# A repeated expert pass with 96 places and stationary weights in strips of 64 columns

**Profile.** One profiled execution on the slowest core, in us unless ns is written; L12 is line 12 of the kernel. 1 busy time (PEld: TensorE's weight loads), 2 busy tenths in 40 slices (PEclk: granted clock), 3 DMA queues, 4 the chain that ended last, 5 costly groups with the idle time before them and its releaser, 6 DMA issues.

```text
span 1936.8 us, 30815 instructions
## 1 busy us (share of the span) xinstructions
PE 1844.6 (95%) x13550; PEld 1422.1 (73%) x13550; DVE 561.2 (29%) x1326; ACT 234.5 (12%) x495; POOL 11.7 (1%) x24
## 2 busy tenths in 40 slices
PE   6998899999999999899979999999999999999996
PEld 4876688878888887788867666766666766788753
DVE  1345431289960334433341000001110000200103
ACT  0121121020000222212031000000000000000001
POOL 0000000000000000000000000000000000000000
PEclk9999999999999999999989999999999999999998
DMA  9434434268854342113209999999999999988793
GB/s 389 162 109 159 173 109 154 109 242 308 322 213 152 119 144 88 48 46 109 89 1 407 420 421 421 421 421 420 420 420 421 421 421 420 402 311 302 273 422 153
DMA packets 73734, 511.40 MB, mean 264 GB/s; under 512 B 9346, under 2 KB 10818, under 8 KB 12036
## 3 DMA queue, kind: packets, MB, share of 16 engines
q1 hardware_dynamic: 72964, 508.82, 66.4%
q0 software_dynamic: 640, 0.66, 0.1%
HBM read 507.74 MB, written 1.70 MB: 263 GB/s over the span
## 4 chain that ended last, share of the span: by engine, by line
PE 53%; DMA 8%; DVE 1%; SPq 1%; ACT 1%; issue 0%; ACTq 0%; DVEq 0%
PE bank L626 22%; PE bank L1197 9%; DMA area<-in_moe 8%; PE bank L1211 7%; PE bank L1221 5%; PE bank L1010 3%; PE bank L1232 1%; PE bank L1049 1%; SPq L539 1%; PE bank L850 1%; PE bank L810 0%; PE bank L834 0%; PE bank L840 0%; ACT xT L1429 0%; PE bank L990 0%
## 5 line engine op out<-in xcount | busy, mean ns | idle before, releaser
L626 PE MATMUL bank<-hT,area 128*128 128x256 f32 (+1 forms) x2080 | 461.9, 382 | 2.4 <-DVE hT L1640 2.1
L626 PEld LDWEIGHTS bank<-hT,area 128*128 128x128 f32 (+1 forms) x2080 | 391.7, 190 | 64.9 <-issue 7.1
L626 PEld LDWEIGHTS bank<-mixer,area 128*128 128x128 f32 x2688 | 308.6, 192 | 19.9 <-issue 19.9
L626 PE MATMUL bank<-mixer,area 128*128 128x128 f32 x2688 | 311.3, 275 | 1.0 <-ACT mixer L1592 1.0
L1635 DVE TENSOR_TENSOR hT<-hT,bank 128x256 f32<-128x256 f32 x154 | 64.8, 421 | 718.9 <-ACT hT L1568 578.9
L1197 PE MATMUL bank<-area,mixer 128*64 128x256 f32 x2240 | 252.9, 380 | 8.8 <-DMA area<-in_moe 8.7
L1197 PEld LDWEIGHTS bank<-area,mixer 128*64 128x64 f32 x2240 | 163.6, 137 | 102.5 <-issue 34.4
L1211 PE MATMUL bank<-area,hT 128*128 128x512 f32 x336 | 153.8, 601 | 0.0
L1221 PE MATMUL bank<-area,hT 128*64 128x512 f32 x560 | 127.7, 598 | 2.9 <-DMA area<-in_moe 2.4
L1211 PEld LDWEIGHTS bank<-area,hT 128*128 128x128 f32 x336 | 60.5, 190 | 71.5 <-issue 71.5
L1221 PEld LDWEIGHTS bank<-area,hT 128*64 128x64 f32 x560 | 38.1, 136 | 67.4 <-issue 61.7
(11 more groups left out here) (309 smaller groups left out, 1332.2 us busy)
## 6 DMA issues: line engine op xcount, KB each, us to landing
area<-in_moe SPq DMA_DIRECT2D x336, 1024.0 KB, 25.8
area<-in_mix SPq DMA_DIRECT2D x62, 1024.0 KB, 4.9
area<-in_ada SPq DMA_DIRECT2D x48, 1024.0 KB, 6.1
area<-in_dense SPq DMA_DIRECT2D x33, 1024.0 KB, 7.2
cst<-in_cst SPq DMA_DIRECT2D x1, 2185.5 KB, 19.8
xT<-in_xT SPq DMA_DIRECT2D x1, 1024.0 KB, 16.1
out_yT<-xT SPq DMA_DIRECT2D x4, 256.0 KB, 2.5
mixer<-in_wbB SPq DMA_DIRECT2D x2, 256.0 KB
```

The source lines that it names most:

```text
L626: last = mm(out, a, b, start=(n == 0), stop=(n == len(pairs) - 1), **kw)
```

**Starting point.**

- median of 3 runs: 1938.69 us (1935.96 to 1938.88)
- profiled execution, its own time: 1938.63 us
- profiled execution, span: 1936.8 us
- TensorE matmul busy: 1844.6 us (95%)
- VectorE busy: 561.2 us (29%)
- ScalarE busy: 234.5 us (12%)
- weight tiles of the experts (1 MB each): 336
- HBM read: 507.74 MB, mean 263 GB/s

**Task.**

```python
def _moe_ffn(h, P, i):
    B, T, D = h.shape                       # 256 tokens in all, D = 1024
    xt = h.reshape(B * T, D)
    logits = (xt @ P['moe_router'][i]).astype(F32)
    top_v, top_i = lax.top_k(logits, TOP_K)                 # two of eight
    w = jax.nn.softmax(top_v, axis=-1)
    gates = jnp.sum(w[..., None] * jax.nn.one_hot(top_i, N_EXPERTS, dtype=F32), axis=1)
    out = jnp.zeros_like(xt)
    for e in range(N_EXPERTS):
        y = (jax.nn.silu(xt @ P['moe_w_gate'][i, e]) * (xt @ P['moe_w_up'][i, e])) @ P['moe_w_down'][i, e]
        out = out + gates[:, e:e + 1] * y                   # hidden width 3584
    return out.reshape(B, T, D)
```

**Patch.** The places of expert 2 and of each spill pass go from 128 to 96. In the looped pass the gate and up weights are loaded in strips of 64 columns (two per block of 128, writing the two halves of the partitions), and 96 gathered tokens stream through each. Copies, sigmoids, products, the down weights and the add-back are cut to 96 places. An expert among the first two may spill twice, at 128 and at 224 tokens; the loop's tables get room for ten possible spills, of which five can occur together, and a constant of 100 columns ranks them.

```diff
 MOE_RING = 14
-CAP = [P] * 3 + [P // 2] * 5
-OVER = 4
+LW = 96
+CAP = [P] * 2 + [LW] + [P // 2] * 5
+SPILL = [(r, CAP[r]) for r in range(NE)] + [(r, P + LW) for r in range(2)]
+NSP = len(SPILL)
+OVER = 5
...
+    add("sooner", np.broadcast_to((np.arange(NSP)[None, :] < np.arange(NSP)[:, None]).reshape(-1), (P, NSP * NSP)))
...
+                def loop_strips(out, x, tile, done):
+
+                    for h in range(2):
+                        for c in range(KC):
+                            for half in range(2):
+                                a = P * h + H * half
+                                last = mm(out[HALVES[half], P * h:P * h + LW], m8(tile)[:, c, a:a + H], x[:, c, 0:LW],
+                                          start=(c == 0), stop=(c == KC - 1))
+                    last.then_inc(done, 1)
...
-                def down_wide(first_bank, par, tile, first, final, done):
+                def down_wide(first_bank, par, tile, first, final, done, n=P):
 
                     for c in range(2):
                         for h in range(2):
-                            last = mm(bank[first_bank + h][:, :], mhid[par][:, P * c:P * c + P],
+                            last = mm(bank[first_bank + h][0:n, :], mhid[par][:, P * c:P * c + n],
                                       m2(tile)[:, c, 512 * h:512 * h + 512],
...
                     for half in range(2):
-                        last = gather_half(sel[0], half, 6 + half)
+                        last = gather_half(sel[0], half, 6 + half, LW)
...
-                            one_strip(bank[(i + 1) % 2][:, 0:TW], xg[0], wait_loop_tile(i + 1, 0, j), used_sem(0))
+                            loop_strips(bank[(i + 1) % 2][:, 0:TW], xg[0], wait_loop_tile(i + 1, 0, j), used_sem(0))
                         if i + 1 < N:
-                            one_strip(bank[(i + 1) % 2][:, TW:2 * TW], xg[0], wait_loop_tile(i + 1, 1, j), used_sem(1))
+                            loop_strips(bank[(i + 1) % 2][:, TW:2 * TW], xg[0], wait_loop_tile(i + 1, 1, j), used_sem(1))
                         if i >= 0:
                             pe.wait_ge(sem("moe_loop_hid"), j * N + (i + 1))
-                            down_wide(4, i % 2, wait_loop_tile(i, 2, j), i == 0, i == N - 1, used_sem(2))
+                            down_wide(4, i % 2, wait_loop_tile(i, 2, j), i == 0, i == N - 1, used_sem(2), LW)
...
-                        last = af(xg[0][:, 4 * half:4 * half + 4, :], bk(6 + half, 4, P), ACT.Copy)
+                        last = af(xg[0][:, 4 * half:4 * half + 4, 0:LW], bk(6 + half, 4, P)[:, :, 0:LW], ACT.Copy)
...
-                v.tensor_scalar(crowded[:, 0:3], sorted_key[:, 0:3], float(NE * P), None, ALU.is_gt)
-                v.tensor_scalar(crowded[:, 3:], sorted_key[:, 3:], float(NE * P // 2), None, ALU.is_gt)
...
+                for lo, hi, cap in ((0, 2, P), (2, 3, LW), (3, NE, P // 2)):
+                    v.tensor_scalar(crowded[:, lo:hi], sorted_key[:, lo:hi], float(NE * cap), None, ALU.is_gt)
+                    v.tensor_scalar(excess[:, :, lo:hi], ptab[:, :, lo:hi], -float(cap), None, ALU.add)
+                v.tensor_scalar(crowded[:, NE:], sorted_key[:, 0:2], float(NE * (P + LW)), None, ALU.is_gt)
...
                         dve.wait_ge(sem("moe_loop_sig"), j * N + (i + 1))
-                        mul(msig[par], msig[par], bank[par][:, 0:TW]).then_inc(sem("moe_loop_step"), 1)
+                        gate, up = (bk(par, 4, P)[:, a:a + 2, 0:LW] for a in (0, 2))
+                        soft, out = (shaped(t[par], (2, P))[:, :, 0:LW] for t in (msig, mhid))
+                        mul(soft, soft, gate).then_inc(sem("moe_loop_step"), 1)
```

More of the change, by code:

```diff
@@ L290, in build_program @@
         ptab, gtab, ploop, gloop = cut(2, NE), cut(2, NE), cut(2, 1 + OVER), cut(2, 1 + OVER)
-        first3, onehot, evf = cut(1), cut(OVER, NE), cut(1 + OVER)
+        onehot, evf = cut(OVER, NSP), cut(1 + OVER)
         cut = carver(cst, CST["mask0"][0], CST["tri0"][0])
         lg, top8, idxf, gts, pick2, member, slotno = (cut(2, NE) for _ in range(7))
-        gap, key, sorted_key, orderf, crowded = cut(2, 2), cut(NE), cut(NE), cut(NE), cut(NE)
-        ranked, product, excess, rank = cut(NE, NE), cut(2, NE, NE), cut(2, NE), cut(NE)
+        gap, key, sorted_key, orderf, crowded = cut(2, 2), cut(NE), cut(NE), cut(NSP), cut(NSP)
+        ranked, product, excess, rank = cut(NE, NE), cut(2, NE, NE), cut(2, NSP), cut(NSP)
+        cut = carver(cst, CST["mask0"][0], CST["tri0"][0] + 14 * NE + 4 + 2 * NE + 2 * NSP)
+        gspill, spill = cut(2, NSP), cut(2, OVER, NSP)
+        sooner = shaped(spill.rearrange("p k o n -> p (k o n)"), (NSP, NSP))
         XG, YSB, YBANK = [0, 1, 2, 3, 1], [0, 1, 0, 1, 1], [4, 6, 4, 6, 4]
@@ L1161, in wait_loop_tile, with gather_half, turn_selection @@
                     return loop_at[(i, k)] % MOE_RING
-                def gather_half(chosen, half, out):
+                def gather_half(chosen, half, out, n=P):
                     for m in range(4):
-                        last = acc(bk(out, 4, P)[:, m, :],
-                                   [(hN[:, st, P * (4 * half + m):P * (4 * half + m) + P], chosen[:, st, :])
+                        last = acc(bk(out, 4, P)[:, m, 0:n],
+                                   [(hN[:, st, P * (4 * half + m):P * (4 * half + m) + P], chosen[:, st, 0:n])
                                     for st in range(2)])
                     return last
-                def turn_selection(weighted, out):
+                def turn_selection(weighted, out, n=P):
                     for st in range(2):
-                        last = nc.tensor.transpose(bank[out][:, P * st:P * st + P], weighted[:, st, :], ident)
+                        last = nc.tensor.transpose(bank[out][0:n, P * st:P * st + P], weighted[:, st, 0:n], ident)
                     return last
@@ L1320, in looped_pass @@
                     for half in range(2):
-                        last = gather_half(sel[0], half, 6 + half)
+                        last = gather_half(sel[0], half, 6 + half, LW)
                     last.then_inc(sem("moe_loop_prepared"), 1)
-                    turn_selection(selg[0], 3).then_inc(sem("moe_loop_prepared"), 1)
+                    turn_selection(selg[0], 3, LW).then_inc(sem("moe_loop_prepared"), 1)
                     pe.wait_ge(sem("moe_loop_taken"), j * 2 + 1)
@@ L1339, in looped_pass @@
                             pe.wait_ge(sem("moe_loop_added"), j * 5 + 2)
-                        back_part(ysb[0], selT[0], b, [3, 6, 7, 3][b]).then_inc(sem("moe_loop_back"), 1)
+                        back_part(ysb[0][0:LW], selT[0][0:LW], b, [3, 6, 7, 3][b]).then_inc(sem("moe_loop_back"), 1)
                 for q in range(2):
@@ L1591, in looped_pass @@
                     for half in range(2):
-                        last = af(xg[0][:, 4 * half:4 * half + 4, :], bk(6 + half, 4, P), ACT.Copy)
+                        last = af(xg[0][:, 4 * half:4 * half + 4, 0:LW], bk(6 + half, 4, P)[:, :, 0:LW], ACT.Copy)
                     last.then_inc(sem("moe_loop_taken"), 1)
                     act.wait_ge(sem("moe_loop_prepared"), j * 2 + 2)
-                    af(selT[0], bank[3][:, 0:TOK], ACT.Copy).then_inc(sem("moe_loop_taken"), 1)
+                    af(selT[0][0:LW], bank[3][0:LW, 0:TOK], ACT.Copy).then_inc(sem("moe_loop_taken"), 1)
                     for i in range(-1, N):
@@ L1600, in looped_pass @@
                                 act.wait_ge(sem("moe_loop_hid"), j * N + i)
-                            af(msig[(i + 1) % 2], bank[(i + 1) % 2][:, 0:TW], ACT.Sigmoid)\
+                            af(shaped(msig[(i + 1) % 2], (2, P))[:, :, 0:LW], bk((i + 1) % 2, 4, P)[:, 0:2, 0:LW], ACT.Sigmoid)\
                                 .then_inc(sem("moe_loop_sig"), 1)
@@ L2070, in route @@
                 v.tensor_copy(order_i[:], idxu[:, 2, :]).then_inc(sem("order_known"), 1)
-                chained(v.tensor_copy(orderf, idxu[:, 2, :]))
+                chained(v.tensor_copy(orderf[:, 0:NE], idxu[:, 2, :]))
                 v.scalar_tensor_tensor(slotno, slots[:, 0:2, :], 1.0, member, ALU.add, ALU.mult)
                 chained(v.tensor_tensor(ranked, C("iota8").unsqueeze(1).to_broadcast([P, NE, NE]),
-                                        orderf.unsqueeze(2).to_broadcast([P, NE, NE]), ALU.is_equal))
+                                        orderf[:, 0:NE].unsqueeze(2).to_broadcast([P, NE, NE]), ALU.is_equal))
                 by_rank(ptab, slotno)
@@ L2080, in route @@
                 select_pass(1)
-                v.tensor_scalar(crowded[:, 0:3], sorted_key[:, 0:3], float(NE * P), None, ALU.is_gt)
-                v.tensor_scalar(crowded[:, 3:], sorted_key[:, 3:], float(NE * P // 2), None, ALU.is_gt)
-                v.tensor_scalar(excess[:, :, 0:3], ptab[:, :, 0:3], -float(P), None, ALU.add)
-                chained(v.tensor_scalar(excess[:, :, 3:], ptab[:, :, 3:], -float(P // 2), None, ALU.add))
```

(34 more changed lines are left out.)

**Estimate beforehand.** The prediction took TensorE to bound the loop: 14 units x 1.75 us saved about 24 us, less 1 to 2 us for uneven pairs, giving 1916 us, range 1911 to 1932.

**After the run.** New time over old: 0.9891, so faster.

The changed kernel takes 1915.30 us (median of 4 runs, 1914.48 to 1916.88) against 1937.33 us for the kernel before (4 runs, 1933.26 to 1938.88), a ratio of 0.9891 with a 95% interval of 0.9873 to 0.9908: 22.0 us less. The profiled executions have spans of 1936.8 us before and 1913.0 us after, 23.8 us apart.

What follows compares the result with a forecast made beforehand.

Steps and rivals of the forecast that it cites:

- TensorE sets the pace in the loop: In the repeated expert pass, transfers fill only 0.84 and the clock is granted in full, so TensorE sets the pace.
- A pair costs its stream, 83 ns: In the loop's gate and up, a strip pair costs 83 ns; 64 pairs take 5.3 us instead of 7.1.
- The rival: In the loop, loads don't hide behind the shorter streams; time stays near 1938 us; chance of within 0.2%: 0.07.
- The down stage is unchanged: In each loop unit, down still streams 512 elements a matmul; its eight matmuls stay at 3.4 us.
- uneven pairs: An allowance for the loop's strip pairs: 1 to 2 us subtracted from the saving.
- The unit at 8.8 us, the saving at 24 us gross: A loop unit takes 8.8 us instead of 10.58; 14 x 1.75 saves about 24 us.
- The next pass moves forward with the loop: The pass after the loop is bound by transfers but starts from a full ring, so it moves forward too.
- Smaller gather copies save tenths: The smaller copies of the loop's gather save tenths of a us.
- Routing and constants cost about 1 us, mostly hidden: Extra routing work and larger constants cost about 1 us, mostly hidden.
- The slower case, a third expert above 96 tokens: Third expert holds 97 to 128 tokens, the loop runs twice, about 2053 us; chance of slower 0.12.

**Why the prediction was right.**

**The main cause.** Gate and up of the loop's 14 units went from 7.15 to 5.43 us each, because 64-column strips in the two halves of the partitions load and stream side by side, and each pair then costs its 96 streamed elements (83 ns, or 85 with the ends of the stage) and not a 128-column load (111 ns). Elsewhere in the kernel before, four 128-column loads with a single element streamed behind each also start about 0.11 us apart. Both parts of the change are needed: 96 places with whole blocks of 128 columns took 1936.37 us and strips with 128 places 1939.55 us, beside 1936.85 us for the kernel before, while both together took 1915.30 us. The pairing itself is shown by running the same strips one half after the other, which raised a matmul from 42 to 69 ns and the kernel to 1960.69 us (one run).

The Trainium skill, "TensorEngine Tiling (Array Packing)", section Key Properties, says that different tiles can execute weight loads and matmuls in parallel. The traces agree: six matmul records in flight in the paired order, three inside a run of one half.
**TensorE sets the pace in the loop: right.** The profile before showed no idle TensorE and transfers at 0.84. Afterwards TensorE still has no idle time and the transfers fill 0.94.

**A pair costs its stream, 83 ns, from the 256-element pairs of another pass and the short 64-column loads elsewhere: right.** It measured 83 ns inside the stage, and 85 ns with the first uncovered load and the end of the last matmul in it. Reading the two 64-column rows together was what carried this step: the short loads, 33 ns each, alternate between the two halves too, so the two loads of a pair need 66 ns, less than its stream. A cost taken from the 128-column rows alone would have missed that a load there costs as much as 128 elements. The rival, that loads would not hide behind the shorter streams and the time would stay near 1938 us, came true only for the first load after each change of width.

**The down stage is unchanged: wrong by 0.17 us a unit.** It went from 3.43 to 3.60 us, because the first load is no longer hidden where the weights change between full width and strips. Whole blocks with the same 96-column down weights kept 3.43 us, and strips with 128-column down weights took 3.63. The Trainium skill, "TensorEngine Tiling (Array Packing)", section Key Properties, says that changing the tiling mode drains the engine; the uncovered load agrees with it. Over 14 units the 0.17 us make 2.4 us, a little above the 1 to 2 us that the prediction took off for uneven pairs. So the total came out right with the allowance given to another cause, and that is luck. In the two profiled executions a further 1.65 us of the gain came from a higher clock during the gather ahead of the 14 units, which no step of the prediction had.

**The unit at 8.8 us, the saving at 24 us gross: nearly.** A unit took 9.04 us, and the 14 units saved 22.1 us. The missing 0.2 to 0.3 us a unit is the cost of the two changes of width.

**The next pass moves forward with the loop: right.** From the loop's last down to the end both spans have 114 us (114.3 and 114.0).

**Smaller gather copies save tenths: right.** The copies took 1.09 us before and 0.87 us after.

**Routing and constants cost about 1 us, mostly hidden: as far as single executions show, right.** VectorE's routing steps after the second selection take 0.8 us longer (3.4 us before, 4.2 us after), but the loop's start moved by only 0.5 us, and 0.56 us of delay was already there ahead of the routing, when the layer norm before it made its first product at 999.74 us before and 1000.30 us after. Such shifts are within what executions differ by: with the same code up to there, the kernel with unpaired strips made that product at 996.03 us.

**The slower case, a third expert above 96 tokens: it did not occur.** The looped pass shows 1792 strip records, exactly one pass. For inputs where it does, the loop runs once more; no run here shows that cost.

**What to carry to other kernels.**

When the stream behind each stationary block gets shorter than the block has columns, look at the weight loads first: here cutting 128 streamed elements to 96 was worth nothing until the loads were split into strips for the two halves, and the strips were worth nothing until the stream was shorter. Issue the strips of the two halves alternately, and price a stage from a row that has the same strip width, not from the full-width rows. Then check what the neighbouring resource allows: the transfers went from 0.84 to 0.94 of this stage, so the same step again, another 1.5 us a unit, would end on them.

**What the runs showed of the hardware that was not expected.**

- A change between full-width weights and 64-column strips leaves the first load uncovered: the down stage took 3.60 and 3.63 us beside strips, and 3.43 us beside whole blocks. With the way back, the two changes cost about 0.3 us a unit.
- Without alternation the two halves still overlap at the borders of their runs: four to seven records in flight there and three inside a run, 69 ns a matmul on average where the stream alone is 80.
- After the same 2.23 us of idle time TensorE's granted clock stood at 0.50 during the loop's gather in three executions and at 1.00 in two. The gather took 5.46 us before, 5.47 us with 128-place strips and 6.97 us with the unpaired strips, against 3.81 us after and 3.81 us with whole blocks. The 96 places don't decide it: the unpaired kernel gathers 96 places too. Its timeline:

```profile
1662.92 6.97 PE L633 MATMUL bank<-mixer 128*128 128x96 f32 x32 [2.23 <-DVE mixer L1652]
```

So 1.65 us of the 23.8 us between the two profiled spans came with the clock and not with the change.
